# The last feed-forward pass with its gate and up products made by seven block products in place of eight

## What was changed

In the last pass the sequence becomes: tiles 0 to 3 as before, with the down step of part 0, and then for parts 2 to 10 the gate and the up of two tiles at once. For these the weight block of 1,024 by 256 is taken as two by two blocks (512 by 128), the activations as two by two blocks (512 features by 288 tokens), and the product of the two is made of seven block products of sums of blocks, each of four contraction steps with 288 columns. The sums of the activations are made once (`half_dve`), in four slots of tiles 1 and 2, the sums of the weights for each pair and matrix on DVE (`weight_sums`). Weight pieces are now units of 512 columns, split by ACT and POOL as before. The seven products share three PSUM banks; ACT copies four intermediate values out (`wk`), and DVE adds them. The down step of a part comes after the gate and up of the next one. Beside this, the store of seven eighths of S5's u is issued behind the loads of its first eighth (`h_rest`).

```diff
+        def wino_slots(p):
+            for w_mat in (w_gate[1], w_up[1]):
+                w = len(WG)
+                banks = {r: (next_bank[0] + i) % 3 for i, r in enumerate("XZY")}
+                next_bank[0] += 1
+                WG.append(dict(p=p, up=w % 2, banks=banks, earlier={r: bank_user[b] for r, b in banks.items()}, raw=len(XS), slot=len(SLOTS)))
+                for r, b in banks.items():
+                    bank_user[b] = ("product", w, r)
+                for i in range(2):
+                    XS.append(("pair", w, w_mat[:, :, (2 * p + i) * P:(2 * p + i + 1) * P]))
+                for j in range(7):
+                    unit_no[(w, j)] = len(UNITS)
+                    UNITS.append(dict(w=w, j=j, size=1, raw=len(XS) - 2))
+                yield w
...
+        def wino_down(p):
+            us = []
+            for j in range(2):
+                XS.append(("down", len(UNITS), w_down[1][(2 * p + j) * P:(2 * p + j + 1) * P, :]))
+                us.append(len(UNITS))
+                unit_no[("down", p, j)] = len(UNITS)
+                UNITS.append(dict(w=None, part=p, size=2, raw=len(XS) - 1))
+            for c in range(2):
+                gs = [group("down", 1, c, m, [], 1) for m in range(KD)]
+                for g in gs:
+                    G[g]["units"] = us
+                yield gs
...
+                if no == 3:
+                    for step in (("pair", 0), ("pair", 1), ("pair", 2), ("down", 0), ("pair", 3), ("wino", W_FIRST)):
+                        yield (step[0], layer, half, step[1])
+                    for p in range(W_FIRST, PARTS):
+                        yield "wdown", layer, half, p - 1
+                        yield ("wino", layer, half, p + 1) if p + 1 < PARTS else ("wdown", layer, half, p)
+                    continue
...
+        for k in range(4):
+            SLOTS[std[2 + k]]["tk"].append(k)
+        for w in range(0, NW, 2):
+            sg, su = WG[w]["slot"], WG[w + 1]["slot"]
+            ahead = WG[w - 1]["slot"] + 1 if w else sg - 1
+            SLOTS[ahead]["xs"].append(w)
+            SLOTS[ahead]["xu"] += [unit_no[(w, j)] for j in range(4)]
+            SLOTS[sg]["xu"] += [unit_no[(w, 4)], unit_no[(w, 5)], unit_no[(w, 6)], unit_no[(w + 1, 0)]]
+            for j in range(1, 7):
+                w_at[(w, j)] = unit_no[(w + 1, j)]
+            part = WG[w]["p"] - 1
+            w_at[(w + 1, 1)], w_at[(w + 1, 3)] = unit_no[("down", part, 0)], unit_no[("down", part, 1)]
+            SLOTS[WG[w - 1]["slot"] if w else sg - 2]["xl"] += [WG[w]["raw"] + i for i in range(4)]
+            SLOTS[sg]["xl"] += [UNITS[unit_no[("down", part, i)]]["raw"] for i in range(2)]
...
+        def bank_free(eng, user):
+            if user is None:
+                return
+            if user[0] == "group":
+                used(eng, user[1])
+            else:
+                _, w, r = user
+                if r == "X" and not WG[w]["up"]:
+                    eng.wait_ge(sem("use_a"), USES["a"] + 4 * (w // 2) + 3)
+                else:
+                    eng.wait_ge(sem("c_v"), cv_no[(w, r)])
...
+        def unit_hi(act, u):
+            U = UNITS[u]
+            src_, hi, _ = unit_parts(u)
+            for i in range(U["size"]):
+                act.wait_ge(sem(pos_user[U["pos"] + i - 8][0]), pos_user[U["pos"] + i - 8][1])
+            if U["w"] is None:
+                raw_in(act, U["raw"])
+            elif U["j"] in (0, 1, 5):
+                raw_in(act, U["raw"] + U["j"] // 5)
+            else:
+                act.wait_ge(sem("s_d"), 4 + 4 * U["w"] + {2: 2, 3: 3, 4: 1, 6: 4}[U["j"]])
+            act.activation(hi, src_, ACT.Copy).then_inc(sem("x_hi"), 1)
+        def unit_lo(pool, u):
+            src_, hi, lo = unit_parts(u)
+            pool.wait_ge(sem("x_hi"), HALVES + u + 1)
+            pool.tensor_tensor(lo, src_, hi.bitcast(F32), ALU.subtract).then_inc(sem("x_lo"), 1)
...
+        def weight_sums(dve, w, which):
+            R = WG[w]["raw"]
+            a11, a12, a21, a22 = raw_slab(R)[:, 0:512], raw_slab(R)[:, 512:D], raw_slab(R + 1)[:, 0:512], raw_slab(R + 1)[:, 512:D]
+            s1, s2 = ws[:, 0, :], ws[:, 1, :]
+            if 1 in which:
+                raw_in(dve, R)
+                raw_in(dve, R + 1)
+                if w:
+                    dve.wait_ge(sem("x_lo"), HALVES + unit_no[(w - 1, 4)] + 1)
+                else:
+                    dve.wait_ge(sem("x_lo"), HALVES)
+                    dve.wait_ge(sem("yo_mm"), 8)
+                dve.tensor_tensor(s1, a21, a22, ALU.add).then_inc(sem("s_d"), 1)
+                dve.wait_ge(sem("s_d"), 4 + 4 * w + 1)
+                dve.tensor_tensor(s2, s1, a11, ALU.subtract).then_inc(sem("s_d"), 1)
+                dve.wait_ge(sem("s_d"), 4 + 4 * w + 2)
+                dve.tensor_tensor(a21, a11, a21, ALU.subtract).then_inc(sem("s_d"), 1)
+            if 4 in which:
+                if w:
+                    dve.wait_ge(sem("x_lo"), HALVES + unit_no[(w - 1, 6)] + 1)
+                dve.wait_ge(sem("s_d"), 4 + 4 * w + 3)
+                dve.tensor_tensor(ws4[:], a12, s2, ALU.subtract).then_inc(sem("s_d"), 1)
...
+        def half_dve(dve, k):
+            def row(v, f):
+                return v[:, f * 576:(f + 1) * 576].bitcast(F32)
+            if k:
+                dve.wait_ge(sem("x_lo"), 4 * k)
+            r0, r1 = trow[:, 0, :], trow[:, 1, :]
+            free(dve.tensor_tensor(r0, row(hB, k), row(lB, k), ALU.add))
+            own(dve, dve.tensor_tensor(r1, row(hB, k + 4), row(lB, k + 4), ALU.add))
+            own(dve, dve.tensor_tensor(tsum[:, 0, :], r0[:, W_N:576], r0[:, 0:W_N], ALU.subtract))
+            free(dve.tensor_tensor(r0[:, W_N:576], r1[:, W_N:576], r0[:, W_N:576], ALU.subtract))
+            own(dve, dve.tensor_tensor(tsum[:, 1, :], r1[:, W_N:576], tsum[:, 0, :], ALU.subtract))
+            dve.tensor_tensor(tsum[:, 2, :], r1[:, 0:W_N], tsum[:, 1, :], ALU.subtract).then_inc(sem("s_d"), 1)
...
+        ROLE = "XZXYXYX"
+        def moving(j, k):
+            if j in (2, 3, 4, 5):
+                i = {4: 0, 2: 1, 3: 2, 5: 3}[j]
+                return half_sum(i, k, 0), half_sum(i, k, 1)
+            o = (k + (4 if j else 0)) * 576 + (W_N if j == 6 else 0)
+            return hB[:, o:o + W_N], lB[:, o:o + W_N]
+        def wino_pe(pe, w):
+            for j in range(7):
+                at = UNITS[unit_no[(w, j)]]["pos"] % 8
+                pe.wait_ge(sem("x_lo"), HALVES + unit_no[(w, j)] + 1)
+                if j in (0, 1, 3):
+                    bank_free(pe, WG[w]["earlier"][ROLE[j]])
+                else:
+                    pe.wait_ge(sem("x_cp"), 4 * w + {2: 1, 4: 2, 5: 3, 6: 4}[j])
+                out = ps[:, WG[w]["banks"][ROLE[j]], 0:W_N]
+                for k in range(4):
+                    o = 512 * (at % 2) + k * P
+                    wh, wl = whi[:, at // 2, o:o + P], wlo[:, at // 2, o:o + P]
+                    bh, bl = moving(j, k)
+                    pe.matmul(out, wh, bh, start=j in (0, 1, 3) and k == 0, stop=False, skip_group_check=True)
+                    pe.matmul(out, wh, bl, start=False, stop=False, skip_group_check=True)
+                    mm = pe.matmul(out, wl, bh, start=False, stop=k == 3, skip_group_check=True)
+                mm.then_inc(sem("w_pr"), 1)
...
+        def wino_act(act, w):
+            g = WG[w]
+            bank = {r: ps[:, b, 0:W_N] for r, b in g["banks"].items()}
+            silu = w // 2 * 4
+            for j in range(7):
+                if j in (0, 2, 3, 4):
+                    c = {0: 0, 2: 1, 3: 2, 4: 3}[j]
+                    if w and c < 2:
+                        act.wait_ge(sem("c_v"), cv_no[(w - 1, "ZY"[c])])
+                    elif w:
+                        act.wait_ge(sem("c_v"), cv_no[(w - 1, "S")])
+                    else:
+                        act.wait_ge(sem("yo_mm"), 8)
+                    act.wait_ge(sem("w_pr"), 7 * w + j + 1)
+                    act.activation(wk[:, c, :], bank[ROLE[j]], ACT.Copy).then_inc(sem("x_cp"), 1)
+                if not g["up"]:
+                    if j == 2:
+                        act.wait_ge(sem("c_v"), cv_no[(w, "Z")])
+                        act.activation(ab4[:, 0, :], ab4[:, 0, :], ACT.Silu).then_inc(sem("use_a"), 1)
+                    elif j == 5:
+                        act.wait_ge(sem("c_v"), cv_no[(w, "S")])
+                        act.activation(ab4[:, 3, :], ab4[:, 3, :], ACT.Silu).then_inc(sem("use_a"), 1)
+                    elif j == 6:
+                        act.wait_ge(sem("w_pr"), 7 * w + 7)
+                        if w:
+                            act.wait_ge(sem("c_v"), cv_no[(w - 1, "X")])
+                        else:
+                            for b in range(2):
+                                act.wait_ge(sem(f"y_out{b}"), 16 * 2)
+                        act.activation(ab4[:, 1, :], bank["X"], ACT.Silu).then_inc(sem("use_a"), 1)
+                        act.wait_ge(sem("c_v"), cv_no[(w, "Y")])
```

(131 more changed lines are left out.)

71 lines of the change are left out of this document (67 added, 4 removed).

## The computation

```python
D_MODEL, FFN_HIDDEN = 1024, 2816

def swiglu(h, w_gate, w_up, w_down):
    return (jax.nn.silu(h @ w_gate) * (h @ w_up)) @ w_down

for layer in range(2):
    ...                                   # mixer of the layer, added to xp and xs
    xp = xp + swiglu(rmsnorm(xp, norm_ffn[layer]), ffn_w_gate[layer], ffn_w_up[layer], ffn_w_down[layer])
    xs = xs + swiglu(rmsnorm(xs, norm_ffn[layer]), ffn_w_gate[layer], ffn_w_up[layer], ffn_w_down[layer])
y_prompt, y_sample = rmsnorm(xp, norm_final), rmsnorm(xs, norm_final)
```

## The kernel as it stood

| | before |
|---|---|
| median of 3 runs | 2515.78 us |
| profiled execution, its own time | 2516.34 us |
| its span in the trace | 2514.6 us |
| PE busy | 2433.1 us (97%) |
| PEld busy | 2214.2 us (88%) |
| DVE busy | 1152.6 us (46%) |
| ACT busy | 861.1 us (34%) |
| POOL busy | 1223.4 us (49%) |
| chain that ended last, share of PE | 88% |

### Its profile

How to read it: one execution, slowest core, us unless ns; L and a number is a source line. 1 busy time by engine, 2 the same in 40 slices (tenths; PEclk the granted TensorE clock), 3 DMA queues, 4 the chain that set the end, 5 groups by cost and what they waited for, 6 DMA issues and landing times.

```text
span 2514.6 us, 39538 instructions
## 1 busy us (share of the span) xinstructions
PE 2433.1 (97%) x16058; PEld 2214.2 (88%) x16058; DVE 1152.6 (46%) x1990; ACT 861.1 (34%) x1234; POOL 1223.4 (49%) x766
## 2 busy tenths in 40 slices
PE   7999988899999999999999999899999999999998
PEld 6999967688789788999999888788888979999998
DVE  6799568756521522534444316443543142223223
ACT  5323345654532423122222434132234243121213
POOL 5455432433365646434444658344445565444544
PEclk9999989899999999999999999999999999999999
DMA  6228776353254543454444333555553223322222
GB/s 174 95 72 320 258 194 140 89 155 109 70 166 157 184 150 93 137 147 130 126 143 118 93 92 92 158 154 162 154 157 85 78 75 118 92 77 85 78 83 72
DMA packets 413923, 322.46 MB, mean 128 GB/s; under 512 B 86752, under 2 KB 370336, under 8 KB 412592
## 3 DMA queue, kind: packets, MB, share of 16 engines
q1 hardware_dynamic: 406656, 292.07, 40.1%
q0 software_dynamic: 5936, 26.69, 2.7%
q10 hardware_dynamic: 1152, 1.18, 0.1%
HBM read 258.78 MB, written 61.10 MB: 127 GB/s over the span
## 4 chain that ended last, share of the span: by engine, by line
PE 88%; DVE 5%; POOL 2%; issue 2%; ACT 2%; DMA 1%; SPq 0%; POOLq 0%; DVEq 0%; ACTq 0%
PE ps L259 27%; PE ps L261 26%; PE ps L260 26%; DVE sa L715 1%; PE ps L757 1%; PE ps L773 1%; PE ps L1641 1%; PE ps L1635 1%; PE ps L1616 1%; PE ps L744 1%; PE ps L747 1%; DMA bt<-dBT 1%; POOL wlo L253 1%; PE ps L1520 1%; DVE fbuf L345 1%
## 5 line engine op out<-in xcount | busy, mean ns | idle before, releaser
L253 POOL TENSOR_TENSOR wlo<-raw,whi 128x1024 fp32r<-128x1024 f32 x332 | 806.3, 2433 | 762.8 <-ACT whi L249 761.3
L259 PE MATMUL ps<-hB,whi 128*128 128x320 f32 (+1 forms) x1792 | 535.0, 299 | 3.9 <-POOL lB L1807 3.2
L260 PE MATMUL ps<-lB,whi 128*128 128x320 f32 (+1 forms) x1792 | 531.8, 297 | 0.0
L261 PE MATMUL ps<-hB,wlo 128*128 128x320 f32 (+1 forms) x1792 | 531.7, 297 | 0.0
L249 ACT ACTIVATE whi<-raw 128x1024 fp32r<-128x1024 f32 x332 | 346.8, 1053 | 515.6 <-PE ps L261 392.1
L1306 DVE TENSOR_TENSOR fb<-ps,ab 128x512 f32<-128x512 f32 (+2 forms) x156 | 83.6, 536 | 866.7 <-PE ps L261 792.6
L259 PE MATMUL ps<-hA,whi 128*128 128x512 f32 x896 | 357.8, 399 | 2.6 <-POOL lA L1272 0.9
L260 PE MATMUL ps<-lA,whi 128*128 128x512 f32 x896 | 350.9, 392 | 0.0
L261 PE MATMUL ps<-hA,wlo 128*128 128x512 f32 x896 | 350.6, 391 | 0.0
L259 PE MATMUL ps<-rh,whi 128*128 128x320 f32 (+2 forms) x1032 | 343.0, 332 | 7.6 <-DVE xA L1317 4.4
L259 PEld LDWEIGHTS ps<-hB,whi 128*128 128x128 f32 x1792 | 341.5, 191 | 6.8 <-POOL lB L1807 3.7
(11 more groups left out here) (315 smaller groups left out, 3502.3 us busy)
## 6 DMA issues: line engine op xcount, KB each, us to landing
raw<-in_ffn_w_gate SPq DMA_DIRECT2D x88, 512.0 KB, 3.9
raw<-in_ffn_w_up SPq DMA_DIRECT2D x88, 512.0 KB, 3.9
raw<-in_ffn_w_down SPq DMA_DIRECT2D x88, 512.0 KB, 3.3
raw<-in_ssm_w_glu SPq DMA_DIRECT2D x32, 512.0 KB, 4.0
raw<-in_ab_w_in SPq DMA_DIRECT2D x20, 512.0 KB, 4.4
raw<-in_ab_w_out SPq DMA_DIRECT2D x16, 512.0 KB, 3.8
bt<-dBT SPq DMA_DIRECT2D x16, 512.0 KB, 3.9
tm<-dT SPq DMA_DIRECT2D x16, 512.0 KB, 4.2
```

What stands on the lines that cost most here:

```text
L253: pool.tensor_tensor(wlo[:, slot(t), :], raw[:, t % 2, :], whi[:, slot(t), :].bitcast(F32), ALU.subtract).then_inc(sem("w_lo"), 1)
L259: pe.matmul(out, wh, rh, start=first, stop=False)
L260: pe.matmul(out, wh, rl, start=False, stop=False)
L261: return pe.matmul(out, wl, rh, start=False, stop=last)
```

## Timing with the edit

Slower: a run takes 1.7% more time than it did.

The changed kernel takes 2559.66 us (median of 4 runs, 2556.14 to 2561.32) beside 2514.68 us for the kernel before (4 runs on the same chip): a ratio of 1.0173, 95% interval 1.0155 to 1.0191. It is 45 us slower.

A forecast was written before the change was run, and what follows sets the result against it. The prediction took TensorE's matmuls to bound the last pass. It summed 2515.8 - 28.8 + 17 + 3 - 6 to about 2501 us, and with a little overlap forecast 2499 us, range 2484 to 2511.

The forecast's parts named there:

- The seven block products: Gate and up of the last pass: 22.4 us for two tiles instead of 25.6, saving 28.8 us over nine pairs.
- The splits on ScalarE and GpSimd: Weight splitting in the last pass: claimed to fit, with GpSimd at about 25 us of a part's 35 us.
- the rival that feared their chains: In-order ScalarE and GpSimd chains lose 2.5 us more per pair, giving about 2522 us; chance of slower 0.07.
- the right stall: Down step from the second pair on: TensorE uses three banks, then waits for the first eviction, eight times.
- the price of that stall: TensorE's wait for the first eviction in the down step: 2.1 us, eight times, 17 us given back.
- The sums: Four weight sums on VectorE ahead of the down step's first evictions: about 0.65 us per operation of 512 columns.
- Their start: Weight sums hold VectorE until about 3.8 us into the down step; TensorE's three banks hold 2.2 us of work.
- The clock: Down-step stalls: counted as 2.1 us of waiting each, with no term for a lower TensorE clock.
- The four activation sums and the first pair: Early in the last pass: activation sums and the first pair cost perhaps 3 us more.
- The move of S5's store: S5's first u, where TensorE waits 9.9 us in two places: about 6 us expected back.

## Afterwards

### Why the prediction was wrong

It forecast 2499 us and a gain of 0.7%; the kernel took 2559.66 us beside 2514.68, 1.7% slower. The main cause is the place of the four weight sums, which VectorE makes ahead of the first evictions of a down step. With these same sums put between the evictions, the kernel took 2500.04 us: their place alone cost about 60 us, more than the whole net loss of 45.

**What was right.** The seven block products save what was forecast: two tiles of gate and up fell from 25.6 to 22.7 us, 26.4 us over nine pairs (28.8 forecast), and no wait of TensorE is listed within them. The splits on ScalarE and GpSimd keep up; the rival that feared their chains would have put the loss in the wrong place. And the prediction named the right stall, in the right place, eight times.

**The step that failed: the price of that stall.** It was put at 2.1 us each, 17 us in all; it cost 8.8 us each, 70.6 us in all. Three terms made the difference: of the 6.7 us more, about 2.5 are longer sums, 1.8 their later start and 2.2 the clock; the rest is TensorE's restart after its waits.

- *The sums.* They were priced at 0.65 us for 512 columns from VectorE's evictions (0.424 us for 256 columns and 0.492 for 320; a straight line gives 0.70), which read one operand from PSUM and one from SBUF. The sums read two from SBUF, and such an operation waits for the end of GpSimd's instruction under way. Beside a GpSimd that splits weights they took 0.68, 1.16, 1.64 and 1.57 us, 5.05 in place of 2.6, and the wait for the first eviction was 5.2 us. Three runs show the mechanism. Of the sums cut to 8 columns, three of four still took 0.78 to 1.19 us, and ended within 0.05 us of GpSimd's instruction. With GpSimd held back, three of the four took 0.69 us and the kernel 2538.42 us. With the second operand in PSUM all took 0.69 us beside a busy GpSimd, and the kernel 2532.64 us. The Trainium skill says this on the page GPSIMD Engine Reference, section 1. Specifications: GpSimd's SBUF interfaces are shared with VectorE, with contention for VectorE instructions that have two SBUF inputs or run in a two-port mode. The traces here agree (1.64 beside 0.69 us for the same sum), and add that the wait runs to the end of the instruction. The prediction's own working could have warned of it: it put GpSimd at 25 of 35 us in each part, so that an operation of this kind would mostly meet it.
- *Their start.* The prediction had VectorE free for the sums 1.2 us into the down step, so that 1.0 of the 2.2 us of work in TensorE's three banks was left to cover them. It came to them after 3.0 us: an addition of two SBUF operands for the products had itself taken 2.12 us beside GpSimd (0.73 us in the fastest version tried, where GpSimd splits a down slab earlier). So TensorE had all but used up its banks when the sums began, and the stall was the whole of the sums and 0.13 us: 5.05 and 5.18 us in the changed kernel, 3.24 and 3.37 with 8 columns, 3.22 and 3.36 with GpSimd held, 2.74 and 2.87 with one operand in PSUM. The shorter waits for VectorE at the second and third groups, up to 0.6 us, go with that late start: where the addition fell from 2.12 to 0.73 us, the wait left in a down step fell from 0.7 to 0.3 us.
- *The clock.* The prediction took a stall at its length. Behind each of the eight, the granted clock stood at 0.50, and matmuls of 256 columns came every 0.21 us in place of 0.12. With matmuls of no use put into the stall, the clock stayed at 1.00 and the kernel took 2540.15 us; its eight down steps were 17 us shorter in all. That is the price of the low clock, a further 2.2 us for each stall of 5.2. The Trainium skill, TensorE: Matmul & The Clock Gate, Part 1, has the throttled state as the default that activity releases. The runs agree: 1.00 with the stall filled, 0.50 without. The profile before showed the same behind the wait at S5's first u, where the clock was at a mean of 0.61.

**Two smaller terms.** The four activation sums and the first pair were put at 3 us; the stretch up to the end of the first down step grew by 9.9 us. TensorE waited 4.9 us for a weight slab whose split stood behind them in GpSimd's queue, and the clock fell again. Placing them apart, or later, only moved the wait: neither made a difference that can be measured. The move of S5's store was put at 6 us; with the store moved alone the kernel was 13.3 us faster (ratio 0.9949, 0.9937 to 0.9962), as it took away 9.0 us of waits, not 6, and the low clock behind them. This gain is part of the changed kernel's time: without it the seven products would have cost some 58 us (45 and 13.3, if the two simply add up, which no run tested).

**What the change is worth.** With the weight sums between evictions, the activation sums apart, the last product's work first and a down slab split earlier, the kernel takes 2490.01 us, ratio 0.9909 (0.9892 to 0.9926). Of its 24 us, about 13 are the store's and 11 the seven products'. The other 15 of their 26 us are still given back: 6 us in the down steps, mostly 0.6 us each, 7 us from the start of the pass to the end of the first down step, the low clock there included, and 2 us at the first pair; how to get these was not found.

### What to carry to other kernels

Price a VectorE operation by a row with the same kinds of operands, not only of the same width: with two SBUF operands it waited for the rest of GpSimd's instruction, here up to 1.0 us on top of 0.69, so put such work where nothing waits behind it, or take an operand from PSUM. Work placed ahead of an eviction counts against the PSUM banks in hand, here 2.2 us of three groups, and so does all that VectorE is still busy with when the step begins; whatever goes beyond that costs TensorE the wait and then a low clock behind it. Move the place of such an operation before giving up the change: the same instructions were 60 us apart.

### What the runs showed of the hardware that was not expected

- A VectorE addition of two SBUF operands waits for the GpSimd instruction under way, even with 8 columns (0.78 to 1.19 us beside 0.15 with GpSimd idle). GpSimd pays as well: its split of 512 columns took 1.74 us beside these sums and 1.30 without.
- The cast of 288 columns from SBUF to SBUF, with one operand, took 2.40 us beside a GpSimd instruction of 2.69 us in the changed kernel, and 0.31 us with GpSimd idle, so not only operations with two operands wait.
- A stall of 2.9 us, in the run with one operand in PSUM, already brought the clock to 0.50 behind all eight of its stalls, with a wait of 0.6 us shortly ahead of each; the waits of 0.7 us and less in the down steps of the fastest version did not.
